# A kernel of two transformer blocks: the setup stage joined to the first stage, with Pool adding the first squares

## What was changed

The setup block is gone. Its five parts are functions (`setup_sp`, `setup_pe`, `setup_act`, `setup_pool`, `setup_dve`) that run at the head of each engine's queue of the first stage, so there is no barrier behind them; waits for single semaphores stand in its place. The order of the two ada segments is turned: the scale's rows come first, the shift's second. Pool squares tiles 1, 3 and 5 and adds each to the square of the tile ahead of it; TensorE sums the three pairs and tiles 6 and 7. VectorE makes scaled tiles 0 and 1 behind the fifteenth row (the two buffers they go to are the slots of rows 13 and 14), and ScalarE's high parts of tiles 0 and 1 wait for the shift: that of tile 0 for the first column, which TensorE reduces into a bank of its own. Ln and Exp come ahead of the two weight splits on ScalarE. Line 682's and 685's instructions move behind the norm. The core of the diff:

```diff
             def act(self, act):
...
                     act.wait_ge(self.scaled, last * DK + k + 1)
+                    if k < 2:
+                        act.wait_ge(self.shifted, k + 1)
...
+            def dve_scaled(self, dve, k):
+                if k == 0:
+                    dve.wait_ge(self.rstd_done, self.rounds)
+                nc.vector.scalar_tensor_tensor(out=cbuf[:, k % 2, :], in0=self.src[:, k, :], scalar=self.gain(k),
+                                               in1=self.rstd[self.rounds - 1], op0=ALU.mult, op1=ALU.mult)\
+                  .then_inc(self.scaled, 1)
...
-                dve.wait_ge(self.rstd_done, last + 1)
                 for k in range(DK + 1):
-                    if k < DK:
-                        if k >= 2:
-                            dve.wait_ge(self.op_lo, k - 1)
-                        nc.vector.scalar_tensor_tensor(...)
+                    if 2 <= k < DK:
+                        dve.wait_ge(self.op_lo, k - 1)
+                        self.dve_scaled(dve, k)
...
-        with nc.Block("setup") as block:
+        def setup_pool(pool):
...
+            for i in range(3):
+                k = 2 * i + 1
+                pool.wait_ge(x_copied, k + 1)
+                nc.gpsimd.tensor_tensor(squares[:, k, :], xt[:, k, :], xt[:, k, :], ALU.mult).then_inc(x_pool_squared, 1)
+                pool.wait_ge(x_pool_squared, i + 1)
+                pool.wait_ge(x_squared, i + 1)
+                nc.gpsimd.tensor_tensor(squares[:, k - 1, :], squares[:, k - 1, :], squares[:, k, :], ALU.add).then_inc(x_paired, 1)
+        def setup_sp(sp):
...
-                    sp.dma_start(ada_slots[slot], ada_rows(n // DK, n % DK)).then_inc(s_ada[slot], 16)
+                sp.dma_start(ada_slots[slot], ada_rows(1 - n // DK, n % DK)).then_inc(s_ada[slot], 16)
...
+        def setup_pe(pe):
...
+            turn(0)
+            turn(1)
+            params()
+            for k in range(2, DK):
+                turn(k)
+                if k == 5:
+                    sums(0)
+            sums(2)
+            pe.wait_ge(ada_added, DK)
+            reduce_ada(up[1], 0, ada_acc[0]).then_inc(ada_reduced, 1)
+            sums(4)
+            sums(6)
+            sums(7)
+            pe.wait_ge(par_copied, 1)
+            pe.wait_ge(x_copied, DK)
+            pe.wait_ge(ada_added, 2 * DK)
+            for j in range(DK):
+                o = down[0][:, 0:1] if j == 0 else up[1][:, HALF + j:HALF + j + 1]
+                mm = nc.tensor.matmul(o, ada_acc[1][:, j * P:(j + 1) * P], onesF[:, 0:1], start=True, stop=True)
+                if j in (0, DK - 1):
+                    mm.then_inc(ada_reduced, 1)
...
+        def setup_act(act):
...
+                nc.scalar.activation(xt[:, k, :], down[k % 2][:, :], ACT.Copy).then_inc(x_copied, 1)
+                if k % 2 == 0 or k == DK - 1:
                     act.wait_ge(x_copied, k + 1)
                     nc.scalar.activation(squares[:, k, :], xt[:, k, :], ACT.Square).then_inc(x_squared, 1)
-                for w in range(AHEAD):
-                    split_hi(act, At(w))
-                act.wait_ge(x_summed, 1)
-                norm_mix.act_rstd(act, 0)
+            act.wait_ge(x_summed, 1)
+            norm_mix.act_rstd(act, 0)
+            for w in range(AHEAD):
+                split_hi(act, At(w))
+            act.wait_ge(par_copied, 1)
+            act.wait_ge(s_small, 16 * 7)
+        def setup_dve(dve):
...
+                if n == 13:
+                    dve.wait_ge(par_copied, 1)
+                    dve.wait_ge(ada_reduced, 1)
+                    ch.link(modulate(1, up[1][:, 0:DK]))
+                    ch.link(gains(0, "pre_mix_g", 1))
+                if n == 14:
+                    dve.wait_ge(ada_added, 15)
+                    norm_mix.dve_scaled(dve, 0)
+                    norm_mix.dve_scaled(dve, 1)
+            split_lo(dve, At(0))
+            dve.wait_ge(ada_reduced, 2)
+            nc.vector.tensor_tensor(mod[:, 0:1], down[0][:, 0:1], par[:, 0:1], ALU.add).then_inc(shifts, 1)
+            dve.wait_ge(ada_reduced, 3)
+            nc.vector.tensor_tensor(mod[:, 1:DK], up[1][:, HALF + 1:HALF + DK], par[:, 1:DK], ALU.add).then_inc(shifts, 1)
+            split_lo(dve, At(1))
...
         def in_sp(sp):
+            sp.wait_ge(x_copied, DK)
             norm_mix.sp(sp)
+            sp.wait_ge(x_turned, DK)
```

More of the change, by code:

```diff
@@ new lines, in setup_pe, with params, turn, sums @@
+        def setup_pe(pe):
+            pe.sem_inc(used, RING)
+            pe.wait_ge(s_pool, 11)
+            pe.wait_ge(s_c, 16)
+            nc.tensor.transpose(cond_turned, c_in, identF[0:DK, 0:DK]).then_inc(cond_done, 1)
+            def params():
+                pe.wait_ge(s_par, 16 * n_par)
+                for c in range(3):
+                    mm = nc.tensor.transpose(up[1][:, HALF + c * P:HALF + (c + 1) * P], par_in[:, c, :], identF[:, :])
+                mm.then_inc(par_turned, 1)
+            def turn(k):
+                if k >= 2:
+                    pe.wait_ge(x_copied, k - 1)
+                for b in range(NB):
+                    if k == 0 and b % 4 == 0:
+                        pe.wait_ge(s_x[b // 4], 16)
+                    mm = nc.tensor.transpose(down[k % 2][:, b * P:(b + 1) * P], xin[:, b, k * P:(k + 1) * P],
+                                             identF[:, :])
+                mm.then_inc(x_turned, 1)
+            def sums(k):
+                if k < 6:
+                    pe.wait_ge(x_paired, k // 2 + 1)
+                else:
+                    pe.wait_ge(x_squared, k - 2)
+                mm = sum_squares(x_sums, squares[:, k, :], k == 0, k == DK - 1)
+                if k == DK - 1:
+                    mm.then_inc(x_summed, 1)
+            turn(0)
[19 more added lines that the diff above has]
+                    mm.then_inc(ada_reduced, 1)
+            pe.wait_ge(s_pool, SETUP_STEPS)
+            pe.wait_ge(consts, 3)
@@ new lines, in setup_act @@
+        def setup_act(act):
+            act.wait_ge(s_pool, 1)
+            srcs = {"ffn_conv_w01": a["ffn_conv_w"][0, 0:2, :].rearrange("t (j p) -> (t j) p", p=P),
+                    "ffn_conv_w2": a["ffn_conv_w"][0, 2:3, :].rearrange("t (j p) -> (t j) p", p=P),
+                    "ml_conv_w": a["ml_conv_w"][0].rearrange("t (j p) -> (t j) p", p=P),
+                    "ml_norm_g": a["ml_norm_g"][0], "pool_b_2": a["pool_b_2"][0]}
+            r = 0
+            for name, k in PAR_ROWS:
+                if not name.startswith("pad"):
+                    src = srcs[name] if name in srcs else a[name].rearrange("a (j p) -> (a j) p", p=P)
+                    act.dma_start(par_in[r % P:r % P + k, r // P, :], src).then_inc(s_par, 16)
+                r += k
+            act.sem_inc(hi_done, RAW)
+            act.sem_inc(up_free, 2)
+            act.wait_ge(cond_done, 1)
+            nc.scalar.activation(csig, cond_turned, ACT.Sigmoid).then_inc(c_sig, 1)
+            nc.scalar.preload_act_table_set(LN_EXP)
+            act.wait_ge(consts, 1)
+            act.wait_ge(s_pool, SETUP_STEPS)
+            nc.scalar.activation(identR[:, :], identF[:, :], ACT.Copy).then_inc(consts, 1)
+            nc.scalar.activation(bandR[:, :, :], band, ACT.Copy).then_inc(consts, 1)
+            for k in range(DK):
+                act.wait_ge(x_turned, k + 1)
+                nc.scalar.activation(xt[:, k, :], down[k % 2][:, :], ACT.Copy).then_inc(x_copied, 1)
+                if k % 2 == 0 or k == DK - 1:
```

225 lines of the change are left out of this document (76 added, 149 removed).

## The computation

```python
c_act = jax.nn.silu(c)
mod = c_act @ w_ada[l] + b_ada[l]
sh1, sc1, g1, sh2, sc2, g2 = [t[:, None, :] for t in jnp.split(mod, N_MOD, axis=-1)]
h = rms_norm(x, pre_mix_g[l]) * (1.0 + sc1) + sh1
y = token_mixer(h, w_in[l], ...)
```

## Baseline

| | |
|---|---|
| median of the runs, us | 2305.07 (2302.49 to 2307.42) |
| span of the profiled execution, us | 2307.9 |
| TensorE busy | 2218.0 us, 96% of the span |
| VectorE busy | 1617.7 us, 70% |
| ScalarE busy | 1089.5 us, 47% |
| Pool busy | 795.6 us, 34% |

### One profiled run, no edit

The page is one execution under the profiler, slowest core; times in us unless marked ns, Lnnn a source line. Parts: engine busy times, 40 slices in busy tenths (PEclk is TensorE's granted clock), DMA queues, the critical chain, the costliest instruction groups (busy, mean ns, idle before and its releaser), DMA issues. The chain is left out here.

```text
span 2307.9 us, 29073 instructions
## 1 busy us (share of the span) xinstructions
PE 2218.0 (96%) x10136; PEld 1787.9 (77%) x10136; DVE 1617.7 (70%) x2247; ACT 1089.5 (47%) x1877; POOL 795.6 (34%) x579
## 2 busy tenths in 40 slices
PE   6999998999899999999998999999999999999998
PEld 4778887686678888888876767767778888887887
DVE  6468447626999999985797379994575555556686
ACT  5232256735644444455445368882343333334533
POOL 1030024513533232342023626661274444433310
PEclk9999999999999999999999999999999999999999
DMA  9156622033133333289944230003422333339986
GB/s 348 56 174 212 203 85 64 26 128 115 45 111 101 105 101 110 81 296 394 335 165 139 72 101 19 23 5 110 145 69 98 107 101 106 101 119 320 354 277 228
DMA packets 282565, 331.82 MB, mean 144 GB/s; under 512 B 18281, under 2 KB 180409, under 8 KB 282049
## 3 DMA queue, kind: packets, MB, share of 16 engines
q1 hardware_dynamic: 279760, 322.57, 41.4%
q0 software_dynamic: 2208, 7.37, 0.9%
q10 hardware_dynamic: 465, 0.17, 0.0%
HBM read 251.11 MB, written 78.94 MB: 143 GB/s over the span
## 5 line engine op out<-in xcount | busy, mean ns | idle before, releaser
L2643 PE MATMUL ps<-sum_hi,whi 128*128 128x512 f32 x640 | 249.5, 390 | 1.0 <-DVE wlo L2809 0.7
L2645 PE MATMUL ps<-sum_hi,wlo 128*128 128x512 f32 x640 | 249.0, 389 | 0.0
L2644 PE MATMUL ps<-sum_lo,whi 128*128 128x512 f32 x640 | 249.0, 389 | 0.0
L2669 PE MATMUL ps<-sum_lo,whi 128*128 128x512 f32 x616 | 240.7, 391 | 2.0 <-ACT arena L2754 2.0
L2671 PE MATMUL ps<-sum_lo,wlo 128*128 128x512 f32 x616 | 239.7, 389 | 0.0
L2670 PE MATMUL ps<-sum_lo,whi 128*128 128x512 f32 x616 | 239.7, 389 | 0.0
L2643 PE MATMUL ps<-hhi,whi 128*128 128x512 f32 x480 | 188.3, 392 | 9.0 <-DVE cbuf L3324 3.3
L226 DVE TENSOR_TENSOR wlo<-raw,whi 128x1024 fp32r<-128x1024 f32 x56 | 78.4, 1406 | 159.6 <-ACT whi L221 159.5
L2644 PE MATMUL ps<-hlo,whi 128*128 128x512 f32 x480 | 188.2, 392 | 0.0
L2645 PE MATMUL ps<-hhi,wlo 128*128 128x512 f32 x480 | 188.0, 392 | 0.0
L1732 POOL TENSOR_TENSOR cbuf<-cbuf,attn_stats 128x1024 f32<-128x1024 f32 x80 | 151.5, 1894 | 94.0 <-DVE attn_stats L1993 94.0
(11 more groups left out here) (450 smaller groups left out, 5575.2 us busy)
## 6 DMA issues: line engine op xcount, KB each, us to landing
shared<-ffn_blocks SPq DMA_DIRECT2D x154, 256.0 KB, 5.1
lead_work<-in_w_down SPq DMA_DIRECT2D x105, 256.0 KB, 4.4
arena<-in_w_down SPq DMA_DIRECT2D x100, 256.0 KB, 4.1
raw<-in_w_up SPq DMA_DIRECT2D x36, 512.0 KB, 5.1
ffn_blocks<-chunk_work SPq DMA_DIRECT2D x66, 256.0 KB, 2.3
ffn_blocks<-lead_work SPq DMA_DIRECT2D x66, 256.0 KB, 2.3
raw<-in_w_in SPq DMA_DIRECT2D x32, 512.0 KB, 4.7
arena<-in_w_ada SPq DMA_DIRECT2D x32, 512.0 KB, 5.5
```

What stands on the lines that cost most here:

```text
L2643: nc.tensor.matmul(o, hi[:, ws], mhi, start=fresh and k == 0, stop=False, skip_group_check=True)
L2644: nc.tensor.matmul(o, hi[:, ws], mlo, start=False, stop=False, skip_group_check=True)
L2645: mm = nc.tensor.matmul(o, lo[:, ws], mhi, start=False, stop=(k == 3), skip_group_check=True)
L2669: nc.tensor.matmul(o, hi[:, ws], mhi, start=fresh, stop=False, skip_group_check=True)
```

## Forecast, written ahead of the run

The first product's start, set by VectorE's chain, was taken to bound the kernel; Pool's turns (13.8 us) and a longer path behind the scaled tile moved it +13.6: 2305.07 + 13.6 = 2318.7 us, range 2308.5 to 2324.

## Timing with the edit

Change in run time: +0.37%.

The changed kernel is slower. Over eleven runs each its median is 2314.83 us (2310.56 to 2319.11), that of the kernel before 2307.14 us (2302.49 to 2310.21); the ratio is 1.0037 with an interval of 1.0027 to 1.0047, so +8.5 us, between 6.2 and 10.8 (the two medians by themselves differ by 7.7).

The account below looks back on a forecast made before the run.

Parts of the forecast that it names:

- One moment sets the first stage: First stage hangs on the first product's start, 46.35 us; TensorE's single wait, 5.7 us, ends with the first low part.
- Sign and mechanism: Slower (0.90): six Pool instructions and VectorE's ada rows take turns; rows some 3.6 us instead of 1.28; forecast 0.66.
- rival A2: Pool runs beside VectorE's rows without turns; first product +4.4 to +6.2 us, 2309.4 to 2311.2; chance 0.13.
- Not slower (B): Pool takes no turns and is faster, shift's matmuls hold the clock up before the products; 2303.6 us; chance 0.07.
- A4: Pool's setup starts behind its wait, moving its chain 2.05 to 12.2 us; 2318.7 to 2328.1, nearer 2321; chance 0.04.
- The size of the turns: Among VectorE's ada rows, each of Pool's six instructions adds 2.3 us, in all 13.8; bounds 0 and 14.4.
- Who is last at the first scaled tile: VectorE, free at 50.2 us, comes later than 1/rms at 47.4, leaving 2.8 us in hand for the sums.
- rival A3: Clock falls in TensorE's sums: three tiles take up to 10.6 us instead of 5.3; 2320 to 2322; chance 0.10.
- From the scaled tile to the product: Row, splits and shift reduction (1.84 to 3.7 us) now stand between; product at 59.0 to 60.8, +12.7 to +14.5.
- Barrier and SP's queue: Barrier's 0.71 us goes, counted inside the walk; SP's parking of x 16.3 us later, costed at nothing.
- The ramp: First products at half clock, 46.35 to 52 us, left as long; an earlier clock gives back at most 2.8 us.
- From the product to the end: Everything behind the first product has time to spare, so what this start moves, the end moves with it: +13.6 us.

Follow-up runs that it names:

- experiments 11 and 12: Kernel before with setup joined to the first stage, plus 24 and 54 unused TensorE matmuls before the first product; 2313.81 and 2332.64 us against 2307.24.
- Experiments 5 to 7: Kernel before plus six Pool instructions into an unread tile: whole adds, copies or half-wide adds; single executions 2310.29, 2301.53 us (copies) and 2311.15 (half-wide).
- Experiments 1: Changed kernel without Pool's six instructions, ScalarE squaring and TensorE summing all eight tiles; 2314.13 us against 2306.07 for the kernel before, ratio 1.0036.
- experiment 4: Changed kernel with scaled tiles 0 and 1 moved behind the sixteenth row and first weight split; 2312.75 us, ratio 1.0031 to the kernel before.
- experiment 3: Kernel before with the setup block joined to the first stage, barrier gone, no other edit; 2304.05 us, ratio 0.9993.
- experiment 11: Kernel before with setup joined to the first stage, plus 24 unused TensorE matmuls ahead of the first product; 2313.81 us against 2307.24, ratio 1.0031.
- experiment 8: Changed kernel plus unused TensorE matmuls, 9 behind the sums and 4 behind the shift's reduction; 2316.26 us, ratio 1.0045 to the kernel before.

## Review

### Why the prediction was right, and where it was off

**One moment sets the first stage.** Right. Behind the shift's reduction TensorE has one wait up to 330 us, and of experiments 11 and 12, which delay the first product and nothing else, the second starts it 18.9 us later than the first and ends 18.8 later.

**Sign and mechanism.** Right: Pool and VectorE take turns; rival A2 would have had rows of 1.28 beside Pool. Six instructions of VectorE are stretched, as foreseen, to between 2.73 and 3.19 us where some 3.6 was expected. Not slower (B) fell with it. A4 too: Pool's first instruction started at 19.11, right behind ScalarE's copy. The Trainium skill (GPSIMD Engine Reference, section 2.1 Instruction dispatch) speaks of about 6 us for the first call to a freshly loaded kernel; here the first call took 2.58 us, as little as the later ones, so if the code was fetched, it was fetched in the 9.79 idle us ahead.

**The size of the turns.** This term was mis-sized: 13.8 us foreseen (2.3 each), 10.0 measured (1.66 each). The prediction read "one for one" from two instructions that met in mid-course, the scan at 114.58 and the half-wide instruction at 585.47, and charged VectorE nearly the whole of Pool's duration, the same for a square as for an add. Experiments 5 to 7 show that about half a microsecond of each costs nothing, and that a square of one tile costs less (1.45) than an add of two (1.92). One pair of Pool instruction and row came out at 3.0 in place of 3.5, so Pool's sixth ended at 37.23 in place of 39.7. The fifteenth row ended at 46.33 in place of 50.2: 3.9 us early. The first product came 3.2 us early (56.79 against 59.95); the rest went into the wait for 1/rms, 0.4, and a path 0.3 longer than its middle.

**Who is last at the first scaled tile.** Missed. VectorE was to be 2.8 us behind 1/rms; it waited 0.42 us for it. The sums started 2.4 earlier than foreseen, but took 7.11 in place of 5.3, since the clock fell to its lower level in them: rival A3's mechanism came in, worth 1.8 us, and it met a cover of only 1.4 (VectorE was free at 46.33; without it 1/rms would have come near 44.9). Its condition, sums that lose 2.8 us, was set too high because the cover itself hung on the oversized turns.

**From the scaled tile to the product.** 8.8 to 10.6 foreseen, 10.04 measured. The shift's reduction took 3.54, at the upper end of 1.84 to 3.7, and VectorE's wait for it 2.52. Experiments 1 and 4 confirm the term: the same 10.04 without Pool, and 2.68 less when the sixteenth row goes first.

**Barrier and SP's queue.** Right at nothing. The barrier was 0.71 idle us that became a wait for 1/rms (experiment 3). The parking of x was issued at 55.94 in place of 42.37, 13.6 us later and not 16.3, and took 13.8 us to land (the prediction's 73.5 for its end should have read 73.0 by its own terms); no wait of TensorE, and none for a high part, grew by it.

**The ramp.** Taken as unchanged, and in the profiled execution it was: 5.6 us at the lower clock. But this is not a fixed term. Products 0.43 us apart go on for 4.0 us in the profile of experiment 1 and 3.1 in that of experiment 4, both with the shift's reduction ahead as in the changed kernel, and for 4.4 in that of experiment 3, without it. Whether the reduction shortens the ramp isn't shown; the differences from one execution to the next are within the 2.8 us that the prediction allowed for it outside its sum.

**From the product to the end.** "What this start moves, the end moves with it" is right as far as the runs resolve it: by experiments 11 and 12 18.8 us for 18.9, known to a few us. In the two profiles, matched product by product, the changed kernel is 10.4 us later at the first, 10.0 at 1660 us and 9.0 at 2280, and its span is 7.2 longer. The last 1.6 us of that are one wait in the kernel before:

```profile
2286.63 1.09 PE L4045 MATMUL ps<-identF,arena 128*128 128x128 f32 x8 [1.64 <-ACT chunk_work L4076]
```

The changed kernel's execution doesn't have it; experiment 11 has it with a start as late (1.98 us), so it doesn't belong to the lateness but to the single execution. The runs' +8.5 (6.2 to 10.8) holds the 10.4 of the first product as well as the 7.2 of the spans. From the first product to the end the profiled executions take from 2250.9 us (experiment 3, 2298.6 less 47.68) to 2265.1 (experiment 8, 2321.8 less 56.73), so a single span neither confirms nor refutes a shift of 10 us. Which of the small differences on the way are caused by the change isn't settled.

**The number.** It is nearer than its parts. The forecast stood on three runs of the kernel before, 2305.07; in eleven its median is 2307.14, from which +13.6 would have given 2320.7, 5.9 above what was measured. Of these 5.9, the first product's early start is 3.2, mostly the mis-sized turns; the other 2.7 isn't located. That the low starting time hid 2.1 of the miss is luck.

### What to carry to other kernels

Before work goes to a Pool that "stands idle", look at what VectorE does in that time: if its instructions have two SBUF inputs and it is on the path, each Pool instruction costs it Pool's own duration less, here, about half a microsecond, whether or not its result is needed (1.92 of 2.40 us for an add, 1.45 for a square, 0.59 for a copy). Beyond that, put the producer of the slowest hand-over (the last row, which TensorE has to reduce and hand back) ahead of work that only its own engine waits for: in experiment 4 this alone brought the first product 2.68 us forward. And count what a barrier really ends: its idle time is worth nothing if the next operand arrives at the same moment.

### What the runs showed of the hardware

Cost to a VectorE row of 1.28 us with two SBUF inputs, for one Pool instruction beside it: 1.92 for an add of two 128x1024 tiles (2.40 alone), 1.45 for a square of one tile, 0.83 for an add of 128x512 (1.29 alone), 0.59 for a copy of 128x1024 from SBUF.

Sixteen one-column matmuls take 1.84 to 1.95 us at the granted clock of 1.00 and 3.54 at 0.50.

The clock can also fall in the middle of a stream of products without a gap. The windows of TensorE over the same products, in the kernel before, the changed one and the one without Pool:

```profile
148.00:155.00 7.00, 7.00 (x19) 0.53 0.65 198
```

```profile
158.00:166.00 8.00, 8.00 (x25) 0.58 0.69 239
```

```profile
153.00:160.00 7.00, 7.00 (x32) 1.00 0.75 252
```

TensorE is busy throughout in all three, and the first two stood at a mean clock of 0.53 and 0.58 while the third kept 1.00; in the kernel before, 19 products fall into seven microseconds where 32 do at the full clock, and thirteen fewer at 0.23 us each are some 3 us lost (an estimate from these rows). What brings it on in one execution and not in another isn't settled by these runs; it is part of why a few us gained or lost at the start are hard to see in one time.
